# Streaming decoder weights to eight cores: neighbouring 1 MB ring tiles fetched by one 2 MB transfer

## The chip, the cores and the metric

The program runs on all 8 cores of one Trainium2 chip. Every core runs the same instructions on its own data, and no core talks to another. The metric is the device time in microseconds of the slowest core. TensorE is called PE in the profile, VectorE is DVE, ScalarE is ACT, GpSimd is POOL, and SyncE is SP; in this kernel SP does little but start transfers.

## What is computed

The reference is one layer (DEPTH = 1) of a decoder trunk on a sequence of 256 tokens of 1024 features in float32. With one layer, the token mixer is the native sparse attention:

```
mod = silu(c) @ ada_w + ada_b                 # six vectors: shift, scale, gate, for mixer and feed-forward
h   = rms_norm(x, w) * (1 + scale) + shift
y   = nsa_mixer(h)                            # q, k, v projections, compressed / selected / window branches, gated
x   = x + gate_m * y
h   = rms_norm(x, w2) * (1 + scale_f) + shift_f
x   = x + gate_f * ((silu(h @ w_gate) * (h @ w_up)) @ w_down)
```

Nearly all bytes are weights: the conditioning matrix `ada_w`, the input projection, `w_out`, and the feed-forward matrices of hidden size 2816.

## The kernel before

A core owns 64 tokens and one half of the output features; four groups of tokens times two halves make eight cores. Keys and values are computed by every core for all 256 tokens, and the feed-forward part is computed for the core's own 64 tokens over all 2816 hidden units. So every core has to read almost all weights once.

**The stream.** The host lays the weights out as one wide array `stream` of 128 partitions, in the order in which they are used. `stream_plan()` (L71) gives that order as a list `PLAN` of 74 tiles: 63 of them are 2048 floats wide (8192 bytes in each of 128 partitions, 1 MB), one (`gates`, number 22) is 384 wide, and the last ten (`down_end`) are 512 wide (256 KB). The tiles go round a ring in SBUF of `NSLOT = 14` slots, `ring[:, n % NSLOT]`, each `SLOT = 2048` floats wide. Neighbouring slots are contiguous in a partition, and neighbouring tiles are contiguous in a row of the array in HBM.

**SP's loop (L290 to L301)** goes through `PLAN` in order. For tile n from 14 on it first waits until the tile that was in the slot (n - 14) has been used up, by one of three counting semaphores: `used` (PE), `mod_used` (DVE), `v_used` (PE). Then it starts the tile's transfer, whose completion adds 16 to the slot's own semaphore `slot_in[n % NSLOT]`. SP's program is in order: a wait for one slot holds back all later transfers.

**The order of the plan.** Tiles 0 to 13 are `mix` 0 to 7 (weights of the first modulation, used by DVE), `ck` 0 to 3 and `v` 0 to 1 (projections, used by PE): mix0, ck0, v0, mix1, mix2, ck1, mix3, mix4, ck2, v1, mix5, mix6, ck3, mix7. Then come ffn_mod 0 and 1 (14, 15), q 0 to 3 (16 to 19), cw1 0 and 1 (20, 21), gates (22), ffn_mod 2 to 6 (23 to 27), gm 0 to 3 (28 to 31), w_out 0 to 3 (32 to 35), ffn_mod 7 (36), gate0 (37 to 40), up0 (41 to 44), gf 0 and 1 (45, 46), gate1 (47 to 50), up1 (51 to 54), down 0 (55), gate2 (56 to 58), up2 (59 to 61), down 1 and 2 (62, 63), down_end 0 to 9 (64 to 73).

**The consumers.** DVE's `modulate` (L525) waits for a tile, multiplies it with the spread conditioning vector in two instructions (L532) and adds one to `mod_used`. For a `mix` tile j it then writes the column factors (L549) and the modulated, transposed input `hT[:, j]` (L552); PE waits for that (`h_ready`) at the head of step j of its projection loop. PE's `arrived` (L728) waits for a tile; all matmuls of the stream from `q` on go through `col_tiles` (L733, its matmul is L737), those of the projection loop through `project` (L761). The feed-forward part goes in three rounds of 512, 512 and 384 hidden columns for each half (`ROUNDS`). In round r, `half_round("gate", r)` and `half_round("up", r)` (L962) run over that round's tiles, `turn_act` (L998, matmul L1003) transposes the activations of the round before, and after round 0 `in_rows` (L912) spreads the output gate `gf`, for which PE waits on DVE's `gf_cols` (copy L706). `down` (L987) multiplies one tile of the last matrix. `down` 0 stands at the head of round 2; `down` 1, `down` 2 and the ten `down_end` come after `turn_act(2)`. Two DVE instructions (L721, L722) and the transfer of the result end the program.

Of the kernel before, what the change touches and what calls it, by code (L numbers as in the profile page):

```python
# [50 lines left out]
SLOT = 2048  # L51
NSLOT = 14
# [18 lines left out]
def stream_plan():  # L71

    plan = []

    for k in range(KD):
        plan += [("mix", k, 2048)]
        plan += [("ck", k // 2, 2048)] if k % 2 == 0 else []
        plan += [("v", k // 4, 2048)] if k % 4 == 0 else []
    plan += [("ffn_mod", n, 2048) for n in range(2)]
    plan += [("q", n, 2048) for n in range(4)]  # L80
    plan += [("cw1", 0, 2048), ("cw1", 1, 2048)]
    plan += [("gates", 0, KD * GATES)]
    plan += [("ffn_mod", n, 2048) for n in range(2, KD - 1)]
    plan += [("gm", n, 2048) for n in range(4)]
    plan += [("w_out", n, 2048) for n in range(4)]
    plan += [("ffn_mod", KD - 1, 2048)]
    for r, n in enumerate(ROUNDS):
        plan += [("down", 0, 2048)] if r == 2 else []
        plan += [(f"gate{r}", j, SLOT) for j in range(16 * n // SLOT)]
        plan += [(f"up{r}", j, SLOT) for j in range(16 * n // SLOT)]  # L90
        plan += [("gf", j, 2048) for j in range(2)] if r == 0 else []
    plan += [("down", n, 2048) for n in range(1, NDOWN)] + [("down_end", n, 512) for n in range(NDOWN_END)]
    return plan


PLAN = stream_plan()
STREAM_AT = [sum(width for _, _, width in PLAN[:n]) for n in range(len(PLAN) + 1)]
PITCH = STREAM_AT[-1] + 64 - STREAM_AT[-1] % 128 + 128
TILE_AT = {(name, n): at for at, (name, n, _) in enumerate(PLAN)}


MODS = ("mix", "ffn_mod", "gm", "gf")
MOD_AT = {tile: at for at, tile in enumerate(tile for tile in TILE_AT if tile[0] in MODS)}
USED_AT = {tile: at for at, tile in enumerate(tile for tile in TILE_AT if tile[0] not in MODS + ("v",))}

# [9 lines left out]
def trunk_kernel(nc, dram):  # L115
    with ExitStack() as ctx:
        def sem(name):
            return ctx.enter_context(nc.semaphore(name))
# [17 lines left out]
        def sb(name, shape):  # L136
            return at(name, shape, region(sized(shape)))

        ring = sb("ring", [P, NSLOT, SLOT])
# [87 lines left out]
        slot_in = [sem(f"slot_in{i}") for i in range(NSLOT)]  # L227
# [33 lines left out]
        def weights_of(name, n):  # L261

            return ring[:, TILE_AT[name, n] % NSLOT, 0:PLAN[TILE_AT[name, n]][2]]

        def done(name):

            return max(at_n for (n, _), at_n in USED_AT.items() if n == name) + 1
# [19 lines left out]
        @block.sync  # L287
        def _(sp):
            sp.dma_start(x_nat[:, 0, :], dram["x_nat"][0:P, :]).then_inc(x_in[0], 16)
            for n, (name, j, width) in enumerate(PLAN):  # L290
                if n >= NSLOT:

                    before = PLAN[n - NSLOT][0:2]
                    if before[0] == "v":
                        sp.wait_ge(v_used, before[1] + 1)
                    elif before[0] in MODS:
                        sp.wait_ge(mod_used, MOD_AT[before] + 1)
                    else:
                        sp.wait_ge(used, USED_AT[before] + 1)
                at = STREAM_AT[n]  # L300
                sp.dma_start(ring[:, n % NSLOT, 0:width], dram["stream"][:, at:at + width]).then_inc(slot_in[n % NSLOT], 16)  # L301
            sp.wait_ge(out_ready, 1)
            sp.dma_start(dram["result"], out_sb[:]).then_inc(out_done, 16)
            sp.wait_ge(out_done, 16)
# [189 lines left out]
        def _(ve):  # L494
# [30 lines left out]
            def modulate(name, n, out, bias_at):  # L525

                at_n = TILE_AT[name, n]
                ve.wait_ge(slot_in[at_n % NSLOT], 16 * (at_n // NSLOT + 1))
                w = weights_of(name, n)
                for a in range(2):  # L530
                    part = w[:, a * D:(a + 1) * D]
                    ins = v.tensor_tensor_reduce(part, part, c_all[:], 1.0, small[:, bias_at + a:bias_at + a + 1],  # L532
                                                 ALU.mult, ALU.add, out[:, a:a + 1])
                ins.then_inc(mod_used, 1)

                ve.wait_ge(mod_used, MOD_AT[name, n] + 1)

            def second_modulation(j):
                modulate("ffn_mod", j, ffn_mod[:, j, :], SMALL["b_ffn"].start + 2 * j)
                if j == KD - 1:  # L540
                    v.scalar_tensor_tensor(out=scale[:, 1, :], in0=ffn_mod[:, :, 0], scalar=1.0, in1=sm("w_ffn"),
                                           op0=ALU.add, op1=ALU.mult).then_inc(cols_ready, 1)
# [4 lines left out]
            for j in range(KD):  # L547
                modulate("mix", j, mix_mod[:, j, :], SMALL["b_mix"].start + 2 * j)
                link(v.scalar_tensor_tensor(out=scale[:, 0, j:j + 1], in0=mix_mod[:, j, 0:1], scalar=1.0, in1=sm("w_mix")[:, j:j + 1],  # L549
                                            op0=ALU.add, op1=ALU.mult))  # L550
                ve.wait_ge(xn_turned, j + 1)
                v.tensor_scalar(hT[:, j, 0:SEQ], bank[TURN_BANK[j % 2]][:, 0:SEQ], scale[:, 0, j:j + 1], mix_mod[:, j, 1:2],  # L552
                                ALU.mult, ALU.add).then_inc(h_ready, 1)
                if j == 4:
                    ve.wait_ge(own_copied, 1)
                    v.tensor_scalar(xn_own[:], x_own[:], root_own[:], None, ALU.mult).then_inc(own_ready, 1)
# [125 lines left out]
            for n in range(4):  # L682
                modulate("gm", n, gm_col[:, 2 * n:2 * n + 2], SMALL["b_gm"].start + 2 * n)
# [41 lines left out]
        def _(pe):  # L725
            t = nc.tensor

            def arrived(name, n):  # L728
                at_n = TILE_AT[name, n]
                pe.wait_ge(slot_in[at_n % NSLOT], 16 * (at_n // NSLOT + 1))  # L730
                return weights_of(name, n)

            def col_tiles(out, lhs, rhs, first, last):  # L733
# [44 lines left out]
            for k in range(KD):  # L778
                pe.wait_ge(h_ready, k + 1)
                if k + 2 < KD:  # L780
                    turn_x(k + 2)
                if k == KD - 1:

                    pe.wait_ge(own_ready, 1)
                    for q in range(NBLK):
                        last = t.transpose(bank[TURN_BANK[0]][:, q * P:(q + 1) * P], xn_own[:, q * P:(q + 1) * P], ident[:])
                    last.then_inc(own_turned, 1)
                w = arrived("ck", k // 2)
                c0 = (k % 2) * D
                project(k, w[:, c0:c0 + 512], C)  # L790
                last = project(k, w[:, c0 + 512:c0 + D], K)
                if k % 2:
                    last.then_inc(used, 1)
                w = arrived("v", k // 4)
                if k == 0:

                    pe.wait_ge(own_copied, 1)
                c0 = (k % 4) * 512
                last = project(k, w[:, c0:c0 + 512], V)
                if k % 4 == 3:  # L800
                    last.then_inc(v_used, 1)
# [14 lines left out]
            for n in range(4):  # L816
                w = arrived("q", n)
                for kk in range(2):
                    k = 2 * n + kk
                    last = col_tiles(bank[Q_BANK], hT[:, k, SEQ:SEQ + TQ], w[:, kk * D:(kk + 1) * D], k == 0, k == KD - 1)  # L820
                last.then_inc(used, 1)
                if n == 1:

                    pe.wait_ge(c_copied, TT)
                    for block_n in range(3):
                        turn_c(block_n)
                if n == 2:
                    turn_c(3)
# [24 lines left out]
            w = arrived("gates", 0)  # L853
# [89 lines left out]
            for n in range(4):  # L943
# [4 lines left out]
                w = arrived("w_out", n)  # L948
# [13 lines left out]
            def half_round(name, r, b):  # L962

                n = ROUNDS[r]
                slot = TILE_AT[f"{name}{r}", 0] % NSLOT
                there, freed = 0, 0
# [154 lines left out]
```

## Time and profile before

| | us |
|---|---|
| median of the runs before (219.95 to 220.3) | 220.12 |
| the profiled execution | 220.33 |
| its span, core 3 (the slowest, with core 1) | 218.5 |
| spans of cores 0 to 7 | 217.2, 218.5, 217.0, 218.5, 218.4, 217.9, 218.3, 217.6 |
| PE busy, share of the span | 173.1 (79%) |
| DVE busy | 102.6 (47%) |
| ACT busy | 38.7 (18%) |
| POOL busy | 28.6 (13%) |
| HBM read | 70.05 MB, 321 GB/s over the span |

The span runs from the first to the last instruction of one core; the profiled execution took 1.8 us more than its slowest span. Busy times of engines overlap. The trace has one record of every transfer packet, so it shows how much of the time the core's 16 DMA engines moved data. Times of events below are microseconds from the start of the core's span.

### The profile page before, as it was taken

Reading aid. Unit: us, or ns where it says so; the run is one execution under the profiler, and the core shown is the slowest. Engines: PE = TensorE matmul, PEld = TensorE weight load, DVE = VectorE, ACT = ScalarE, POOL = GpSimd, SP = SyncE. Lnnn points to the kernel's source line nnn. Section 1 sums busy time; section 2 is a strip of 40 time slices with the busy share of each in tenths; the row PEclk is TensorE's granted clock in tenths of the full one; section 3 lists DMA queues with packets and bytes.
Section 4 is the critical chain, followed back from the end, with each engine's and each line's share of the span. In section 5 each row is a group of like instructions: output and inputs, shape, how many; then the busy total and the mean of one; then the engine's idle time right before and its main releaser. Section 6 shows DMA issues by size and latency. Waiting matters only on the chain.

```text
span 218.5 us, 2064 instructions; the slowest of 8 cores (217.0 to 218.5 us)
## 1 busy us (share of the span) xinstructions
PE 173.1 (79%) x745; PEld 76.6 (35%) x745; DVE 102.6 (47%) x228; ACT 38.7 (18%) x98; POOL 28.6 (13%) x52
## 2 busy tenths in 40 slices
PE   0238999999999839598596895699988786688894
PEld 0102544444444239453234432233312113233441
DVE  0229859085388978547998992204701001010101
ACT  2220100000025102354797202201002000010000
POOL 7029000007932311000000000100000000000000
PEclk9995999999999997857959699598888888888887
DMA  6899999999999999999999999999999999999980
GB/s 145 269 318 330 348 342 345 339 337 351 343 339 349 325 340 340 321 331 319 339 345 343 337 349 334 340 345 346 336 349 343 339 325 325 312 349 339 299 312 31
DMA packets 11243, 70.33 MB, mean 322 GB/s; under 512 B 1248, under 2 KB 1632, under 8 KB 3168
## 3 DMA queue, kind: packets, MB, share of 16 engines
q1 hardware_dynamic: 10944, 69.54, 94.3%
q10 hardware_dynamic: 288, 0.65, 1.0%
q8 instruction: 6, 0.10, 0.2%
q14 instruction: 5, 0.04, 0.1%
HBM read 70.05 MB, written 0.13 MB: 321 GB/s over the span
## 4 chain that ended last, share of the span: by engine, by line
PE 35%; issue 27%; DMA 25%; DVE 8%; POOL 4%; POOLq 0%; ACT 0%; DVEq 0%
DMA ring<-stream 25%; PE bank L761 17%; PE bank L737 10%; DVE blocks L585 3%; PE bank L835 2%; POOL root L345 2%; DVE ring L532 2%; PE bank L772 2%; PE bank L755 1%; DVE hT L561 1%; PE bank L857 1%; DVE var L570 1%; DVE k_nat L591 1%; PE bank L959 1%; PE bank L845 0%
## 5 line engine op out<-in xcount | busy, mean ns | idle before, releaser
L532 DVE CUSTOM_DVE_ANT_0 ring<-ring,c_all,small 128x1024 f32<-128x1024 f32 x44 | 55.0, 1288 | 22.9 <-DMA ring<-stream 22.8
L737 PE MATMUL bank<-ring,h2T 128*64 128x512 f32 (+1 forms) x192 | 49.6, 662 | 9.3 <-DMA ring<-stream 8.7
L761 PE MATMUL bank<-ring,hT 128*128 128x512 f32 x96 | 42.4, 592 | 0.0
L737 PEld LDWEIGHTS bank<-ring,h2T 128*64 128x64 f32 x192 | 14.8, 156 | 40.9 <-issue 21.0
L761 PEld LDWEIGHTS bank<-ring,hT 128*128 128x128 f32 x96 | 17.7, 190 | 19.6 <-issue 19.6
L345 POOL TENSOR_TENSOR root<-var,minus_half 128x2 f32<-128x2 f32 (+4 forms) x5 | 6.4, 1277 | 79.0 <-DVE var L693 45.4
L879 PE MATMUL bank<-kT,qz 128*128 128x512 f32 x16 | 13.7, 979 | 1.1 <-DVE negmax L645 1.1
L737 PE MATMUL bank<-ring,actT 128*64 128x256 f32 x88 | 13.0, 445 | 1.6 <-DVE act_f L715 0.9
L710 DVE SCALAR_TENSOR_TENSOR sg<-th,bank 128x512 f32<-128x512 f32 (+1 forms) x3 | 1.9, 641 | 24.1 <-ACT th L485 24.1
L365 POOL TENSOR_SCALAR bias<-dist,small 128x256 f32<-128x256 f32 x8 | 8.3, 1033 | 27.9 <-PE bank L755 27.9
L744 PE MATMUL bank<-c_diag,ones 128*128 128x512 f32 x4 | 3.4, 1004 | 9.7 <-DVE c_diag L513 9.7
L715 DVE SCALAR_TENSOR_TENSOR act_f<-sg,bank 128x512 f32<-128x512 f32 (+1 forms) x3 | 1.9, 643 | 19.3 <-PE bank L737 19.2
L485 ACT ACTIVATE th<-bank 128x512 f32<-128x512 f32 (+1 forms) x3 | 1.7, 562 | 51.3 <-PE bank L737 51.3
L426 ACT ACTIVATE prob<-prob,negmax 128x256 f32<-128x256 f32 x16 | 8.0, 500 | 10.8 <-DVE negmax L645 10.8
L737 PEld LDWEIGHTS bank<-ring,actT 128*64 128x64 f32 x88 | 6.5, 153 | 8.3 <-DMA ring<-stream 3.8
L395 ACT ACTIVATE kcv<-bank 128x1024 f32<-128x1024 f32 x2 | 1.9, 1022 | 40.6 <-PE bank L761 40.6
L835 PE MATMUL bank<-ring,blocks 128*64 128x128 f32 x64 | 5.4, 348 | 4.5 <-DVE blocks L585 4.5
L585 DVE TENSOR_TENSOR blocks<-bank,small 64x512 f32<-64x512 f32 (+1 forms) x8 | 7.8, 977 | 0.7 <-PE bank L811 0.6
L890 PE MATMUL bank<-ident,prob 128*128 128x128 f32 x32 | 5.9, 314 | 2.8 <-ACT pt L439 2.7
L645 DVE CUSTOM_DVE_ANT_0 prob<-bank,bias 128x256 f32<-128x256 f32 x16 | 6.2, 422 | 3.5 <-PE bank L879 3.4
L737 PE MATMUL bank<-ring,hT 128*64 128x512 f32 x32 | 7.5, 602 | 0.0
L737 PE MATMUL bank<-ring,oT 128*64 128x512 f32 x32 | 7.3, 595 | 0.0
(164 smaller groups left out, 153.5 us busy)
## 6 DMA issues: line engine op xcount, KB each, us to landing
ring<-stream SPq DMA_DIRECT2D x63, 1024.0 KB, 28.8
ring<-stream SPq DMA_DIRECT2D x10, 256.0 KB, 21.4
x_nat<-x_nat SPq DMA_DIRECT2D x1, 512.0 KB, 6.2
x_nat<-x_nat ACTq DMA_DIRECT2D x1, 512.0 KB, 12.5
ring<-stream SPq DMA_DIRECT2D x1, 192.0 KB, 25.0
result<-out_sb SPq DMA_DIRECT2D x1, 128.0 KB, 1.7
small<-small ACTq DMA_DIRECT2D x1, 121.0 KB, 6.8
```

The costliest lines, as they stand in the source:

```text
L345: g.tensor_tensor(root[0:parts, w], var[0:parts, w], minus_half[0:parts, 0:w.stop - w.start], ALU.pow).then_inc(root_ready, 1)
L365: g.tensor_scalar(bias[:, m, :], dist[:], slope, None, ALU.mult)
L426: s.activation(prob[:, m % 4, br, :], prob[:, m % 4, br, :], ACT.Exp, bias=negmax[:, m, br:br + 1], scale=-1.0, accum_out=den[:, m, br:br ...
L532: ins = v.tensor_tensor_reduce(part, part, c_all[:], 1.0, small[:, bias_at + a:bias_at + a + 1], ALU.mult, ALU.add, out[:, a:a + 1])
L585: last = v.tensor_tensor(dst, src, spread(spread(pos, 1, count), 1, G), ALU.add)
L645: v.tensor_tensor_reduce(prob[:, m % 4, br, :], bank[S_BANK[m % 2]][:, br * SEQ:(br + 1) * SEQ], bias[:, m, :], 1.0, HUGE, ALU.add, ALU.mi ...
L737: ins = t.matmul(out[TQ * ct:TQ * ct + TQ, 0:n], lhs, rhs[:, ct * n:(ct + 1) * n], start=first, stop=last)
L761: last = t.matmul(bank[banks[tt]][:, :], hT[:, k, tt * P:(tt + 1) * P], w, start=(k == 0), stop=(k == KD - 1))
L772: t.matmul(bank[2][TQ * ct:TQ * ct + TQ, :], select[:, tt, TQ * ct:TQ * ct + TQ], x_nat[:, tt, TILE * ct:TILE * ct + TILE], start=(tt == 0 ...
L835: ins = t.matmul(bank[5][TQ * kv:TQ * kv + TQ, 0:P], blocks[:, kv, l, :], w1[kv][:, l * P:(l + 1) * P], start=(l == 0), stop=(l == STRIDE ...
L879: t.matmul(bank[S_BANK[m % 2]][:, :], qz[:, hp, i, :], kT[:, i // 2].rearrange("p b n -> p (b n)"), start=True, stop=True).then_inc(s_read ...
L890: last = t.transpose(bank[PT_BANK[m % 2]][:, to:to + P], prob[:, m % 4, br, kt * P:(kt + 1) * P], ident[:])
```

## The change

Tiles are paired by their number in the plan: an even tile n and the odd tile n + 1 are a pair if both are 2048 wide. That makes 31 pairs; tile 23 (`ffn_mod` 2) stays alone because its neighbour 22 (`gates`) is narrow, and the ten `down_end` tiles stay alone. Since 14 is even, both tiles of a pair always lie in neighbouring slots. SP goes through the plan as before and makes the same waits, but at the first tile of a pair it starts nothing; after the waits of the second it starts one transfer of both tiles, with `max_dma_last_dim=4 * SLOT` (8192). The transfer counts on the semaphore of the first tile's slot only, so `modulate` and `arrived` wait for that semaphore, with a count (`LANDINGS`) of the transfers that have landed on it. Nothing else changes: same bytes, same instructions on the compute engines, same order.

```diff
+PAIRED = [n for n in range(0, len(PLAN) - 1, 2) if PLAN[n][2] == SLOT and PLAN[n + 1][2] == SLOT]
+FIRST_OF = [n - 1 if n - 1 in PAIRED else n for n in range(len(PLAN))]
+LANDINGS = [16 * len({FIRST_OF[m] for m in range(FIRST_OF[n] % NSLOT, FIRST_OF[n] + 1, NSLOT) if FIRST_OF[m] == m})
+            for n in range(len(PLAN))]
...
                 at = STREAM_AT[n]
-                sp.dma_start(ring[:, n % NSLOT, 0:width], dram["stream"][:, at:at + width]).then_inc(slot_in[n % NSLOT], 16)
+                if n in PAIRED:
+                    continue
+                if FIRST_OF[n] == n:
+                    sp.dma_start(ring[:, n % NSLOT, 0:width], dram["stream"][:, at:at + width]).then_inc(slot_in[n % NSLOT], 16)
+                else:
+
+                    slot = (n - 1) % NSLOT
+                    sp.dma_start(ring[:, slot:slot + 2, :].rearrange("p s w -> p (s w)"), dram["stream"][:, at - SLOT:at + SLOT],
+                                 max_dma_last_dim=4 * SLOT).then_inc(slot_in[slot], 16)
...
-                ve.wait_ge(slot_in[at_n % NSLOT], 16 * (at_n // NSLOT + 1))
+                ve.wait_ge(slot_in[FIRST_OF[at_n] % NSLOT], LANDINGS[at_n])
...
-                pe.wait_ge(slot_in[at_n % NSLOT], 16 * (at_n // NSLOT + 1))
+                pe.wait_ge(slot_in[FIRST_OF[at_n] % NSLOT], LANDINGS[at_n])
```

## Rows read from the trace of the kernel before

**Rows 1.** The page's 40 equal slices of the span (5.46 us each)

```profile
PEclk9995999999999997857959699598888888888887
DMA  6899999999999999999999999999999999999980
GB/s 145 269 318 330 348 342 345 339 337 351 343 339 349 325 340 340 321 331 319 339 345 343 337 349 334 340 345 346 336 349 343 339 325 325 312 349 339 299 312 31
```

**Rows 2.** The page's DMA queues and issues (KB each, median us to landing)

```profile
q1 hardware_dynamic: 10944, 69.54, 94.3%
...
ring<-stream SPq DMA_DIRECT2D x63, 1024.0 KB, 28.8
```

**Rows 3.** The chain of work that ended last: start us, us, what

```profile
157.91 33.10 DMA ring<-stream
...
191.23 20.75 DMA ring<-stream
...
212.03 3.37 PE bank L737 x20
```

**Rows 4.** The one transfer issued between 66.0 and 66.4 us (tile 23)

```profile
ring<-stream SPq DMA_DIRECT2D x1, 1024.0 KB, 15.4
```

**Rows 5.** SP's issue instructions, 40 to 60 us: duration ns min/median/max

```profile
L301 SPq DMA_DIRECT2D ring<-stream x7: 327/471/565, 44.7 to 53.7; - x7
```

**Rows 6.** Timeline around mix5, mix6, hT5: start us, us, instruction, idle before

```profile
43.91 1.28 DVE L532 CUSTOM_DVE_ANT_0 ring<-ring,c_all,small 128x1024 f32<-128x1024 f32 x1 [5.57 <-DMA ring<-stream]
...
46.64 0.54 DVE L552 TENSOR_SCALAR hT<-bank,scale,mix_mod 128x256 f32<-128x256 f32 x1
...
47.85 1.29 DVE L532 CUSTOM_DVE_ANT_0 ring<-ring,c_all,small 128x1024 f32<-128x1024 f32 x1 [0.67 <-DMA ring<-stream]
...
50.09 10.47 PE L761 MATMUL bank<-ring,hT 128*128 128x512 f32 x24
```

**Rows 7.** Timeline of DVE around gf1 (tile 46)

```profile
153.42 1.28 DVE L532 CUSTOM_DVE_ANT_0 ring<-ring,c_all,small 128x1024 f32<-128x1024 f32 x1 [0.61 <-DMA ring<-stream]
...
155.95 0.29 DVE L706 COPY gf_rep<-gf_col 128x256 f32<-128x256 f32 x1
```

**Rows 8.** Timeline of PE around gf and gate1

```profile
156.39 0.76 PE L912 MATMUL bank<-ident,gf_rep 128*64 128x128 f32 x8
...
159.90 2.33 PE L737 MATMUL bank<-ring,h2T 128*64 128x512 f32 x8 [0.65 <-DMA ring<-stream]
162.64 2.33 PE L737 MATMUL bank<-ring,h2T 128*64 128x512 f32 x8 [0.41 <-DMA ring<-stream]
```

**Rows 9.** Windows: us, busy (x) by engine (first row: PE alone), PEclk, DMA share, GB/s

```profile
95.00:101.00 6.00, 5.97 (x13) 0.50 1.00 335
...
157.00:180.00 23.00, 18.89 (x71) 4.79 (x67) 1.25 (x2) 1.47 (x3) 0.00 (x0) 0.81 1.00 340
...
206.50:208.90 2.40, 2.37 (x18) 1.54 (x20) 0.00 (x0) 0.00 (x0) 0.00 (x0) 0.81 1.04 355
```

**Rows 10.** Timeline of the tail, core 3

```profile
197.09 2.60 PE L737 MATMUL bank<-ring,h2T 128*64 128x384 f32 x12 [1.03 <-DMA ring<-stream]
...
200.18 2.59 PE L737 MATMUL bank<-ring,h2T 128*64 128x384 f32 x12 [0.50 <-DMA ring<-stream]
...
202.87 0.55 DVE L715 SCALAR_TENSOR_TENSOR act_f<-sg,bank 128x384 f32<-128x384 f32 x1 [8.11 <-PE bank L737]
...
204.03 2.33 PE L737 MATMUL bank<-ring,actT 128*64 128x256 f32 x16
...
206.53 4.96 PE L737 MATMUL bank<-ring,actT 128*64 128x256 f32 x36 [0.17 <-DMA ring<-stream]
212.03 3.34 PE L737 MATMUL bank<-ring,actT 128*64 128x256 f32 x20 [0.54 <-DMA ring<-stream]
```

**Rows 11.** Timeline of PE in the tail, core 1

```profile
200.52 2.59 PE L737 MATMUL bank<-ring,h2T 128*64 128x384 f32 x12 [0.53 <-DMA ring<-stream]
...
212.00 3.34 PE L737 MATMUL bank<-ring,actT 128*64 128x256 f32 x20 [0.34 <-DMA ring<-stream]
```

## The prediction, made before the changed kernel was run

> **What bounds the kernel now.** I read the page's slices first. The DMA line is at nine tenths or more from the third slice to the 38th, with about 340 GB/s under it, while no compute engine is like that throughout [rows 1]. The queue that carries the stream holds 69.54 of the bytes and 94.3% of the time of the 16 engines [rows 2]. Second the chain of waits, from its end: 20 last matmuls, 20.75 us of stream, 33.10 us of stream [rows 3]. The reader is to see that from 157.9 us on the kernel ends when the stream lets it. Before that the transfers ran beside the compute without a break, so nothing done on PE or DVE before 157 moves the end, unless it leaves PE so late that it can't catch up. Third, does the stream itself ever stop for want of a free slot? The windows show DMA shares of 0.99 to 1.00 [rows 9], and the transfer with the shortest time from issue to landing still took 15.4 us [rows 4], where the median is 28.8 [rows 2]. A tile lands every 3.1 us (197.09 to 200.18, rows 10), so even at its thinnest the queue held some four tiles ahead of the new one. So two things can change the time: the rate of the stream, and what is left to do on PE when its last bytes have landed.
>
> **The change, part by part.**
>
> *Issues.* 31 issues of some 0.47 us on SP go, 14.6 us of SP in all [rows 5]. Nothing waits for them: behind SP are only the stream and the result, and the queue is 15.4 us deep at its thinnest [rows 4]. Cost and gain 0; if that cover were gone, each issue on the path would give back 0.47 us.
>
> *Release in pairs.* A pair starts when both slots are free, so its first half starts later, its second half not later than before. That costs only if the queue runs dry between; 15.4 us of cover [rows 4] against a later start that is at most SP's wait for the second slot. I take 0.
>
> *Rate of the stream.* Same bytes, same 8192-byte packets from the same rows. No row has a 2 MB transfer, so I bound it: the slices reach 351 GB/s, and the weakest up to the 37th is 312 [rows 1]; over longer windows it is 335 and 340 [rows 9]. The nearest row on transfer size is the window from 206.5 us on, in which the first 256 KB tiles, with 2048-byte packets, land: 355 GB/s [rows 9]. Four times as many completions for a byte cost nothing that shows there, so half as many should gain nothing. I take 0, and 1.5% (335 against 340) either way for the range: 200 us of stream times 1.5% is 3 us.
> The Trainium skill ("DMA: Bandwidth & Descriptors", section "Bandwidth") would have larger transfers faster, 341 GB/s at 1 MB and 425 at 16 MB on a core alone, and its page "HBM Reference" (section "Specifications") caps a core beside its neighbour at about 358. By that the stream would gain up to a twentieth; by the 256 KB row, nothing.
>
> *The first half waits for the second.* 31 tiles are seen 3.1 us later. Place by place:
>
> Front. mix5 and mix6 are tiles 10 and 11, so mix5 is seen at 47.85 and not 43.91. From arrival to the end of hT5 took 46.64 + 0.54 - 43.91 = 3.3 us, which gives 51.1; PE began step 5 at 50.09 [rows 6]. PE is 1.0 us late from here. Of the other first halves, mix2 and mix3 would come with tiles 5 and 7, which by 3.1 us a tile back from tile 10 landed near 28.4 and 34.6; with 3.3 us for DVE they are ready at 31.7 and 37.9, and PE's steps 2 and 3 began, at 5.2 us a step back from 50.09, near 34.5 and 39.7. mix1, 4, 6 and 7 are second halves and don't move. Through the attention nothing waits for a tile of the ring, and the 1.0 us reaches the feed-forward part.
>
> gf. gf1 (46) now comes with gate1 tile 0 (47). Tile 46 landed by 153.42 and tile 48 by 159.90, so 47 by about 156.7 [rows 7, 8]. DVE needs 155.95 + 0.29 - 153.42 = 2.8 us for it: gf_rep is there at 159.5, not 156.2. PE, which comes to it at 156.39 + 1.0 = 157.4, waits 2.1 us: a new wait. Then L912 (0.76) and the eight matmuls of tile 47 (2.33) bring it to 162.6, and the next pair (48, 49) lands at 162.64 [rows 8]. Hidden, to the tenth. If it weren't, each pair gives room back: PE was idle 4.1 us of the 23 from 157 on [rows 9], and two tiles take 4.7 us in the 6.2 us of a pair.
>
> Tail. up2 tiles 1 and 2 (60, 61) are seen together at 200.18. Their 24 matmuls take 2 x 2.59 = 5.2 us: 205.4, where before the last 12 ended at 202.77. From there to the first matmul of down 1 (act_f, transposes) it took 204.03 - 202.77 = 1.3 us: 206.6. The pair down 1, down 2 (62, 63) lands with tile 63 at 206.53, so it isn't what is late. Now 16 + 16 + 40 = 72 matmuls are left, at 4.96 / 36 = 0.138 us each 9.9 us: 216.5, against 212.03 + 3.34 = 215.4 before [rows 10]. That is +1.1 on core 3. Before, down 1 was done in the time in which down 2 landed; now its 16 matmuls stand in the backlog, 2.2 us, and fill first the 1.1 us of gaps that PE had from 206.53 on (8.84 us for 56 matmuls of 0.138). Core 1, with the same span, is seen at 200.52: 205.7, 207.0, 216.9 against 215.34 before, +1.6 [rows 11]. Bounds: 0 if the backlog is worked off before the last tile lands; 72 at the 2.33 / 16 = 0.146 us of a lone tile gives +0.6 more. I take +1.4 for the slowest core.
>
> *Sum.* 0 + 0 + 0 + 1.4 on the profiled execution's 220.33 (span 218.5): 221.7. The median of the runs is 0.2 lower, 220.12; forecast 221.5.
>
> **The rivals.** A change within 2% either way is about what a measurement of this kernel can tell from none.
>
> (a) *The stream gets faster.* For: it is the bound, and its 335 to 340 GB/s lie below the 355 to which this core can go [rows 9]. Against: that 355 is reached with small transfers, and the engines show no gaps between large ones (share 0.99 to 1.00). At 355 for 338, 200 us lose 9.6 us: 221.5 - 9.6 = 211.9. Half of it gives 216.7. Chance 0.10, half of it beyond 2%. This is what the skill's rule on transfer size would bring.
>
> (b) *The tail is hidden.* The last tiles land a little later in relation to PE, or PE works off its backlog at more than the rate taken, so that the last tile still ends it: 220.1, no change. For: the matmuls need 9.9 us from 206.6 and the last tile was taken up in the last burst from 212.03 on, so a stream 1 to 2 us later, or matmuls a tenth faster, would do; against: 72 matmuls at 0.138 from 206.6 end after the stream on the two slowest cores. Chance 0.12.
>
> (c) *PE's clock in the tail.* Slower. The granted clock was 0.81 in the tail and from 157 on, and 0.50 (1.2 GHz) in a stretch in which PE had been busy without gaps, 95 to 101 us [rows 9]. Pairs make PE's work come in bursts, and the last burst of some 16 us has no gap. If 0.50 falls on the backlog, its 9.9 us become 9.9 x 0.81 / 0.50 = 16.0: 221.5 + 6.1 = 227.6. It decides (over 2%) from 3.0 us more on, a mean granted clock under 0.62 there. Against: 0.81 held for all of the stretch from 157 on, and the busy share over it doesn't change. Chance 0.06.
>
> (d) *The ring starves the stream.* With seven places of 2 MB in place of fourteen, a late release holds back two tiles. Place: tiles 23 to 25, issued when only 15.4 us were queued [rows 4]. Every us without a queued packet costs one us; the 1.0 us by which PE is late there takes the queue to 14.4. It would have to lose 14 us before the first is lost. Chance 0.03; with a loss of 18 us the time is 221.5 + 3.6 = 225.1, which is where it decides.
>
> (e) *The cap isn't in bytes*, and each row goes as one 16 KB packet. Then the stream's packets fall to some 7,000 and below in place of staying at 10,944 [rows 2]; as 2048-byte packets ran no slower than 8192-byte ones [rows 9], the time would be that of the forecast, and it is counted in it.
>
> **How the numbers follow.** Forecast with (e) 0.69, (a) 0.10, (b) 0.12, (c) 0.06, (d) 0.03. The range starts at 218.6, 3 us of stream rate below the forecast's 221.5, which takes in (b) and the weakest part of (a); it ends at 224.2, the lone-tile rate (+0.6) with 2.1 of the 3 us of stream rate on top, since both bounds at once are unlikely. Outside are most of (a), (c) and (d). Faster by over 2% (below 215.7): half of (a), 0.05. Slower by over 2% (above 224.5): (c), half of (d) and a little of the forecast's upper end, 0.08. Within 2%: 0.87.
>
> **What would show it.** 31 issues of 2048 KB and one of 1024 on the page, and 10,944 packets as before. PE about 1 us late at step 5; a wait of PE at L912 for gf_rep near 157 to 159.5, which the chain doesn't hold; PE's waits for the stream half as many, about twice as long, two tiles a burst; from 206.6 on no wait of PE for the stream at all, the last matmul at 216.5 or later, and the chain ending in some 70 matmuls of L737 rather than in 20. The stream still ends in the 39th slice's place, around 213 to 215 us [rows 1]. Wrong if the slices show over 345 GB/s throughout, or a DMA share under nine tenths between 20 and 205 us, or a granted clock under 0.7 in the tail.

## The result, and the profile after

The changed kernel took 220.87 us (median of 43 runs, 220.03 to 222.7) against 220.13 us for the one before, measured beside it. The ratio is 1.0033 with a 95% interval of 1.0021 to 1.0045: no difference by the 2% that a verdict asks for, but slower, by some 0.7 us. One of its 44 executions, and two of the twelve of `uncapped` below, ran in a slower state of the chip and are left out. The profiled execution took 221.2 us, its slowest core, core 5, 219.3.

The page's queue and issue lines answer to [rows 2] (packets, MB, share; then KB and us to landing):

```profile
q1 hardware_dynamic: 10448, 69.54, 93.6%
...
ring<-stream SPq DMA_DIRECT2D x31, 2048.0 KB, 31.1
ring<-stream SPq DMA_DIRECT2D x10, 256.0 KB, 22.1
ring<-stream SPq DMA_DIRECT2D x1, 1024.0 KB, 15.0
```

31 pairs, one lone wide tile, ten narrow ones, as the change says. The packets fell by 496 = 31 x 16: the queue's count holds a completion record for each of the 16 engines of a transfer, and 31 transfers are gone. The page also says how many packets lie under 8 KB, and that tells the descriptor size: 11,243 - 3,168 = 8,075 full ones before, 10,746 - 2,672 = 8,074 after. The descriptors are 8192 bytes still.

The end of the chain of waits (start us, us, what), which answers to [rows 3]:

```profile
164.69 35.57 DMA ring<-stream
...
200.30 4.98 PE bank L750 x24
...
206.59 9.64 PE bank L750 x72
```

Before, the chain went from 20.75 us of stream to 20 matmuls. Now the stream leaves it at 200.3, and from there PE alone carries it: 24 matmuls of up2, the activation, and 72 matmuls of the last matrix without a gap. The matmul's line in the file is now L750, where it was L737. The same in the timeline of PE, core 5, against [rows 10]:

```profile
200.30 4.96 PE L750 MATMUL bank<-ring,h2T 128*64 128x384 f32 x24 [1.56 <-DMA ring<-stream]
205.97 0.62 PE L1016 MATMUL bank<-ident,act_f 128*128 128x128 f32 x3 [0.71 <-DVE act_f L728]
206.52 9.68 PE L750 MATMUL bank<-ring,actT 128*64 128x256 f32 x72
```

And the place around gf and gate1, DVE and then PE, against [rows 7, 8]:

```profile
157.10 1.28 DVE L545 CUSTOM_DVE_ANT_0 ring<-ring,c_all,small 128x1024 f32<-128x1024 f32 x1 [3.76 <-DMA ring<-stream]
...
159.63 0.29 DVE L719 COPY gf_rep<-gf_col 128x256 f32<-128x256 f32 x1
...
160.07 1.12 PE L925 MATMUL bank<-ident,gf_rep 128*64 128x128 f32 x8 [4.90 <-DVE gf_rep L719]
160.95 8.21 PE L750 MATMUL bank<-ring,h2T 128*64 128x512 f32 x24
...
169.41 2.33 PE L750 MATMUL bank<-ring,h2T 128*64 128x512 f32 x8 [0.25 <-DMA ring<-stream]
```

PE waits 4.9 us for `gf_rep`, and it costs nothing: after it the 24 matmuls of tiles 47 to 49 run in one piece and end 0.25 us before the next pair is there. It was close, because they ran at a low clock (0.63 of the full one from 160.0 to 169.2 us): 8.21 us, where core 2 took 6.74. The wait isn't wholly new either: in the kernel before, core 5 waited 0.9 us here, cores 2 and 4 waited 4.1 and 3.1 us; over the eight cores the mean went from 1.4 to 2.3 us.

Where did the 0.7 us come from? Every tile's landing is in the trace, so two sums can be made over the eight cores of each profiled execution: when the last tile landed, and what came after it.

| mean of 8 cores, us | before | after |
|---|---|---|
| last landing of the stream | 213.89 | 212.74 |
| end of the span | 217.92 | 218.06 |
| between them | 4.03 | 5.32 |

So two changes of about the same size go against each other: the stream ended 1.2 us earlier, and what follows it grew by 1.3 us. The first was not forecast; the second was (1.4 us, for the slowest core, on which it grew by 1.5). Each column is one execution. The experiments take both apart.

### The profile page after: what moved, and what is told of

It is laid out like the page before. It is cut to its first block, busy times and chain, and to the rows that moved or that the text cites. A ratio compares the mean times of both kernels' runs of the same rounds, so it can differ in the third digit from the quotient of the medians.

```text
span 219.3 us, 2057 instructions; the slowest of 8 cores (217.4 to 219.3 us)
## 1 busy us (share of the span) xinstructions
PE 171.5 (78%) x745; PEld 77.3 (35%) x745; DVE 102.8 (47%) x228; ACT 38.7 (18%) x98; POOL 30.3 (14%) x52
## 2 busy tenths in 40 slices
DMA packets 10746, 70.32 MB, mean 321 GB/s; under 512 B 752, under 2 KB 1136, under 8 KB 2672
## 3 DMA queue, kind: packets, MB, share of 16 engines
q1 hardware_dynamic: 10448, 69.54, 93.6%
## 4 chain that ended last, share of the span: by engine, by line
DMA 48%; PE 23%; DVE 19%; issue 3%; ACT 2%; SPq 2%; POOL 2%; DVEq 0%
DMA ring<-stream 48%; DVE ring L545 10%; PE bank L750 8%; PE bank L774 5%; PE bank L892 3%; DVE blocks L598 3%; PE bank L848 2%; SPq L313 2%; POOL root L358 2%; DVE prob L658 1%; ACT prob L439 1%; DVE hT L574 1%; PE bank L870 1%; PE bank L941 1%; DVE var L583 1%
## 5 line engine op out<-in xcount | busy, mean ns | idle before, releaser
L750 PE MATMUL bank<-ring,h2T 128*64 128x512 f32 (+1 forms) x192 | 51.9, 699 | 7.1 <-DMA ring<-stream 6.5
L750 PEld LDWEIGHTS bank<-ring,h2T 128*64 128x64 f32 x192 | 16.5, 166 | 39.3 <-issue 26.0
L892 PE MATMUL bank<-kT,qz 128*128 128x512 f32 x16 | 12.6, 908 | 0.9 <-DVE negmax L658 0.9
L750 PE MATMUL bank<-ring,actT 128*64 128x256 f32 x88 | 12.0, 438 | 0.0
L439 ACT ACTIVATE prob<-prob,negmax 128x256 f32<-128x256 f32 x16 | 8.0, 499 | 10.8 <-DVE negmax L658 10.8
L750 PEld LDWEIGHTS bank<-ring,actT 128*64 128x64 f32 x88 | 7.1, 157 | 4.9 <-issue 0.9
L903 PE MATMUL bank<-ident,prob 128*128 128x128 f32 x32 | 5.4, 296 | 3.6 <-ACT pt L452 3.5
L750 PE MATMUL bank<-ring,hT 128*64 128x512 f32 x32 | 7.5, 602 | 0.4 <-DMA ring<-stream 0.4
L750 PE MATMUL bank<-ring,oT 128*64 128x512 f32 x32 | 7.3, 595 | 0.0
```

Source lines behind the costliest of these rows:

```text
L439: s.activation(prob[:, m % 4, br, :], prob[:, m % 4, br, :], ACT.Exp, bias=negmax[:, m, br:br + 1], scale=-1.0, accum_out=den[:, m, br:br ...
L750: ins = t.matmul(out[TQ * ct:TQ * ct + TQ, 0:n], lhs, rhs[:, ct * n:(ct + 1) * n], start=first, stop=last)
L892: t.matmul(bank[S_BANK[m % 2]][:, :], qz[:, hp, i, :], kT[:, i // 2].rearrange("p b n -> p (b n)"), start=True, stop=True).then_inc(s_read ...
L903: last = t.transpose(bank[PT_BANK[m % 2]][:, to:to + P], prob[:, m % 4, br, kt * P:(kt + 1) * P], ident[:])
```

## The experiments

Each run is compared with the kernel before on the same chip in the same session. The first four ran on a chip where that took 220.16 us, the next four where it took 220.34, the last four where it took 223.59; ratios, not times, carry over.

### One pair, or the tail without pairs

In all three, only the list of pairs is changed.

```diff
-PAIRED = [n for n in range(0, len(PLAN) - 1, 2) if PLAN[n][2] == SLOT and PLAN[n + 1][2] == SLOT]
+PAIRED = [... and n < 60]      # tail_single: 29 pairs, tiles 60 to 63 single
+PAIRED = [... and n == 60]     # only_60: up2 1 and 2 alone are a pair
+PAIRED = [... and n == 62]     # only_62: down 1 and 2 alone are a pair
```

> Tiles 60 to 63 come by single transfers again, all pairs below 60 stay (29 pairs). Theory T (the loss sits in the tail, where up2 1 and 2 and down 1 and 2 are seen together and 72 matmuls stand behind): the tail's cost goes, PE waits for the stream again between 206 and 213 us, the last matmul follows the last landing by 0.7 us. Together with the stream's end, which on the mean of the eight cores came 1.2 us earlier with pairs than without (212.7 against 213.9 us), this makes the kernel faster than before by 0.5 to 1.2 us: ratio to before 0.995 to 0.998. Rival F (the loss sits at the front or at gf, where first halves come late): ratio stays at 1.003. Rival N (the earlier end of the stream was scatter): ratio 1.000.

> One pair only, tiles 60 and 61 (up2 1 and 2). Theory T: the whole tail cost comes back by this pair alone, since 72 matmuls stand behind up2 2: 9.7 us from about 206.6 on, ratio 1.004 to 1.007 (no gain of the stream with one pair). If the costs of the two pairs added up, this one alone would cost about half of it, 1.002 to 1.003. Rival F: 1.000.

> One pair only, tiles 62 and 63 (down 1 and 2). Theory T: down 1 waits until 206.5 us where it began at 204.0, and the same 72 matmuls then stand in a row: again the whole tail cost, ratio 1.004 to 1.007, although the changed kernel's trace shows this pair on time for PE on seven cores. If each pair held its own share, 1.002 to 1.003. Rival F: 1.000.

Measured: tail_single 1.0003 (0.9986 to 1.002); only_60 1.0124 (1.0101 to 1.0146); only_62 1.0103 (1.0072 to 1.0134).

Either pair alone brings at least the whole tail cost, so the two don't add; that was expected, and its reason can be read in the timelines. only_60, PE of core 7, and then the window over the first of its lines (us, PE busy, granted clock, DMA share, GB/s):

```profile
200.40 6.27 PE L750 MATMUL bank<-ring,h2T 128*64 128x384 f32 x24 [3.62 <-DMA ring<-stream]
...
207.93 9.68 PE L750 MATMUL bank<-ring,actT 128*64 128x256 f32 x72
```

```profile
200.00:207.00 7.00, 6.27 (x24) 0.66 0.99 324
```

only_62, PE of core 0:

```profile
200.01 2.16 PE L750 MATMUL bank<-ring,h2T 128*64 128x384 f32 x12 [0.93 <-DMA ring<-stream]
202.88 0.55 PE L1016 MATMUL bank<-ident,act_f 128*128 128x128 f32 x3 [0.71 <-DVE act_f L728]
205.80 10.72 PE L750 MATMUL bank<-ring,actT 128*64 128x256 f32 x72 [2.38 <-DMA ring<-stream]
```

In the first, down 1 waits for PE, which is still at up2. In the second, PE is done with up2 and its transposes by 203.4 and stands idle for 2.4 us until down 2 has landed too. Both arrive at the same place: 72 matmuls in a row, from 204 to 208 us on over the eight cores. In the changed kernel both causes are there at once, and only the later one counts.

The cost is larger than theory T had it: 1.0 to 1.2% where 0.4 to 0.7% was expected, and more than that of the kernel with all pairs, whose stream also ended earlier. It isn't a matter of the slowest core alone. The mean of all cores over the timed runs is 217.5 us for the kernel before, 219.5 for only_60 and 219.3 for only_62, so the typical core loses 1.8 to 2.1 us. The traces show a low clock of PE in what exceeds the forecast. In the changed kernel the 24 matmuls behind the pair (60, 61) took 4.96 us and the last 72 took 9.68 us, on all eight cores. In only_60 the 24 took 5.7 to 6.8 us on seven cores (6.27 us at a granted clock of 0.66 above); only core 6 kept its clock:

```profile
198.01 4.96 PE L750 MATMUL bank<-ring,h2T 128*64 128x384 f32 x24 [2.93 <-DMA ring<-stream]
```

In only_62 the 72 matmuls were slow on all eight: 10.99 us on cores 6 and 7, and 9.3 to 10.8 us on the other six, which had come to them at the full clock, where 72 take 7.99 us (core 2 of only_60). What PE did before is the difference between the kernels: it had waited 2.1 to 4.7 us in only_60, 2.1 to 2.9 us in only_62, and 0.2 to 1.6 us in the changed kernel, where the earlier pair (58, 59) keeps it busy for longer. So a single late pair brought the tail and a low clock on top; all pairs together brought the tail alone. That is read from the traces; no run changes the wait alone. Between the last landing and the end lie 6.0 us in only_60 and 5.8 in only_62 on the mean of the cores, against 5.3 in the changed kernel and 4.0 before.

tail_single missed theory T's 0.995 to 0.998, by little, and the miss says something. Its stream ended at 212.7 us on the mean, as in the changed kernel, and the time between that and the end of the span went back from 5.3 to 4.5 us. But not on every core: it was 3.9 to 4.0 us on cores 0 to 4, and 5.1 to 5.5 on cores 5, 6 and 7. PE of core 3, then of core 5, the slowest:

```profile
210.85 3.29 PE L750 MATMUL bank<-ring,actT 128*64 128x256 f32 x20 [0.21 <-DMA ring<-stream]
...
193.83 3.90 PE L750 MATMUL bank<-ring,h2T 128*64 128x384 f32 x12 [2.34 <-DMA ring<-stream]
...
198.34 6.53 PE L750 MATMUL bank<-ring,h2T 128*64 128x384 f32 x32
...
206.14 9.68 PE L750 MATMUL bank<-ring,actT 128*64 128x256 f32 x72
```

and the window over the first of core 5's lines (us, PE busy, granted clock, DMA share, GB/s):

```profile
193.80:197.80 4.00, 3.97 (x13) 0.55 0.99 340
```

The line of core 3 is the form that the tail should have, with a wait for the stream before the last 20. On core 5 the 12 matmuls at the head of the burst of the pair (58, 59) took 3.90 us in place of 2.59, at a granted clock of 0.55, that is, mostly at 1.2 GHz. PE was 1.3 us late from there, the slack was gone, and 72 matmuls stood in a row until the end although all tiles of the tail came singly. Cores 6 and 7 show the same (3.65 and 3.83 us), and no other core does: the three cores with the slow burst are the three with the long end.

Rival F doesn't explain only_60 and only_62, which have no early pair at all and lose most. Rival N, that the earlier end of the stream was scatter, forecast the 1.000 that tail_single measured, and the times don't exclude it: over the timed runs the mean of the cores is 217.2 us against 217.5 before; 0.3 us is all that they show. What speaks against N is that three profiles with early pairs have their last landing at 212.7, 212.7 and (`uncapped`, below) 211.2 us, and the three without at 213.9, 213.4 and 213.7.

### The size of the descriptors

```diff
-                    sp.dma_start(..., max_dma_last_dim=4 * SLOT).then_inc(slot_in[slot], 16)
+                    sp.dma_start(...).then_inc(slot_in[slot], 16)
```

> The changed kernel without max_dma_last_dim: each row of a pair goes as one 16384-byte descriptor instead of two of 8192. If the size of descriptors from 8 KB on doesn't matter to the stream: ratio to before 1.003 as for the changed kernel, packets down by 3968 to about 6480. If the halved number of descriptors speeds the stream: ratio under 1.000, the stream's end 1 us or more earlier. If longer descriptors make the engines uneven: slower than 1.006.

Measured: 0.9974 (0.9955 to 0.9993), the only form in this document with the compute in it whose interval lies below the kernel before, by 0.6 us. The queue's line on its page shows the larger descriptors:

```profile
q1 hardware_dynamic: 6480, 69.54, 94.1%
```

10,448 - 3,968 = 6,480. The stream's last landing was at 211.2 us on the mean of the cores, 1.5 us before that of the changed kernel. So the cap is in bytes and does what it says; and leaving it out is a little better, in this run, which is to be compared with the changed kernel through the ratios alone, as the two were timed in different sessions.

### The stream by itself

Is it the stream that likes larger transfers? Here all compute is left out; SP alone remains and frees a slot by the landing of its tile.

```diff
+            for first, run in groups:                        # run = 1, 2 or up to 4 wide neighbours
+                for m in range(first, first + run):
+                    if m >= NSLOT:
+                        slot, value = landed_of[m - NSLOT]
+                        sp.wait_ge(slot_in[slot], value)
+                sp.dma_start(ring[...], dram["stream"][...], max_dma_last_dim=4 * SLOT).then_inc(slot_in[slot], 16)
```

> The stream by itself: PE, DVE, ACT and POOL compute nothing, the result is a constant, SP starts the same 74 tiles in the same order and reuses a slot as soon as its last tile has landed. Single transfers. Theory S (larger transfers load the stream itself a little faster): this form is the slowest of the four, the stream's end near 212 to 214 us, since 63 transfers of 1 MB run at 3.08 us each. Rival X (the earlier end of the stream in the kernels with pairs comes from less interference by the compute engines or from issue order): all forms of the stream alone end within 0.3 us of each other.

> The stream by itself, wide neighbours in pairs, 8192-byte descriptors, as in the change. Theory S: 0.6% faster than the single form, about 1.2 us less. Rival X: same within 0.3 us.

> The stream by itself, up to four wide neighbours in one transfer (4 MB; 2 MB where the end of the ring cuts a group), 8192-byte descriptors. If a fixed cost for each transfer is what the pairs save (1.2 us for 31 transfers fewer, 0.04 us each), some 14 transfers fewer than in the paired form give 0.5 to 0.6 us more. Rival X: same within 0.3 us.

> The stream by itself, in pairs, each row of a pair as one 16384-byte descriptor. If the number of descriptors counts (the full kernel with these ended its stream 1.5 us before that with 8192-byte ones, on the mean of eight cores): 1.2 to 1.8 us less than the paired form. If that was scatter: same within 0.3 us.

| | time, us | ratio to the kernel before | last landing, mean of 8 cores, us |
|---|---|---|---|
| stream_1 | 217.58 | 0.9879 (0.9862 to 0.9897) | 212.1 |
| stream_2 | 217.69 | 0.9889 (0.985 to 0.9927) | 211.6 |
| stream_4 | 216.59 | 0.9844 (0.9809 to 0.988) | 212.0 |
| stream_2_uncapped | 218.09 | 0.9897 (0.9864 to 0.9931) | 211.9 |

Theory S doesn't carry the 1.2 us. Alone, the stream takes the same time within what four or five runs can tell, in transfers of 1, 2 or 4 MB and with descriptors of 8 or 16 KB: the intervals overlap, and the last landings lie within 0.6 us. That is more than the 0.3 us of rival X, and the 4 MB form has the lowest time, by 1.0 us; so a gain of up to half a percent isn't excluded. The run also gives the floor: all the compute of the kernel before costs 2.8 us on top of the stream alone (220.34 - 217.58).

But beside the compute there is a difference. The window from 158 to 200 us, core 7 of each (for the kernel before the columns are PE busy, granted clock, DMA share, GB/s; for the stream alone there is no PE):

```profile
158.00:200.00 42.00, 32.74 (x140) 0.81 0.99 336
```

The same window in only_60, single transfers but for one pair (PE had come to the feed-forward part late on this core and so has more matmuls here):

```profile
158.00:200.00 42.00, 38.78 (x174) 0.81 1.00 332
```

In tail_single, the same chip and session:

```profile
158.00:200.00 42.00, 33.19 (x140) 0.76 0.99 341
```

In stream_1, single transfers without compute:

```profile
158.00:200.00 42.00, 1.00 0.99 339
```

As means of the eight cores: before 336, only_60 335, only_62 333; after 342, tail_single 341, uncapped 344; the stream alone 341 single, 342 in pairs. From 60 to 100 us it is the same: 334 to 335 with single transfers, 339 to 342 with pairs, 339 for the single stream alone. From 20 to 60 and from 100 to 150 us single transfers and pairs of 8 KB descriptors lie together, at 339 to 343. So in these sessions single transfers lost about 2% of their rate in two of the four stretches while PE and DVE worked, and pairs didn't. That fits the 1.2 us: not a faster stream, but one less disturbed. What in the compute slows the single transfers is open; no run here separates PE's reads from DVE's, or the moments of the issues, and the last four runs, below, don't show it again.

The Trainium skill ("DMA: Bandwidth & Descriptors", section "Bandwidth") has 341 GB/s for a transfer of 1 MB and 425 for 16 MB, on a core alone. With a deep queue and eight cores at work no such step showed between 1, 2 and 4 MB: the stream alone ran at 339 to 345 on every core from 158 to 200 us. The Trainium skill ("HBM Reference", section "Specifications (TRN2)") puts a core's share at about 358; the highest mean of the cores seen here over 40 us or more is 345.

### Pairs only where PE has time

The last four asked whether the gain can be had without the bursts. The first leaves tiles 46, 47 and 60 to 63 single, the second all from tile 46 on; the other two are the same with the cap left out.

```diff
+PAIRED = [... and n not in (46, 60, 62)]   # gf_single, gf_single_16k
+PAIRED = [... and n < 46]                  # front_pairs, front_pairs_16k
```

> The changed kernel with tiles 46, 47 and 60 to 63 single (28 pairs, 8192-byte descriptors). Without the pair (gf1, gate1 0) PE shouldn't wait 3 to 5 us for gf_rep at the head of round 1, and its 24 matmuls after it don't come in one burst. Theory G (that wait with its burst made some cores of the kernel with a single tail late, by a low clock in the burst): ratio to before 0.995 to 0.998. Rival B (bursts of the other pairs of the feed-forward part are enough for the low clock): as the kernel with only the tail single, 1.000.

> Pairs only below tile 46, that is up to the last up0 tile, which PE reaches with tiles in reserve (23 pair starts at most); from gf1 on all single. Theory B: PE's clock and bursts in the feed-forward part are those of the kernel before, and the stream gains only in its first 150 us, where the pairs gained 0.4 of their 1.2 us: ratio 0.997 to 0.999, stream's end near 213.5 us on the mean. If the stream gains as much as with all pairs: 0.995.

> As the one before, with 16384-byte descriptors for the pairs. The full kernel with such descriptors was at 0.997 where the changed kernel was at 1.003. If longer descriptors give the stream 1 us or more: 0.992 to 0.996. If not (the stream alone shows nothing of them): as the one before within 0.2%.

> Tiles 46, 47 and 60 to 63 single, all other wide tiles paired with 16384-byte descriptors. If the gain of the long descriptors (0.6% in the full kernel) and that of the single tail (1.4 us between the last landing and the end) add up: ratio 0.988 to 0.993, stream's end near 211.3 us, the last matmul under 1 us behind it. If the long descriptors' gain was scatter: 0.996 to 0.999.

Measured: gf_single 1.0022 (1.0002 to 1.0042), front_pairs 1.002 (0.9997 to 1.0043), front_pairs_16k 0.9996 (0.9972 to 1.002), gf_single_16k 1.001 (0.9984 to 1.0035).

None reached what was expected; they can't be told from the kernel before or lie just above it. Theory G isn't tested cleanly, because the wait at `gf_rep` didn't go: it lasted 2.0 to 4.5 us on four cores of gf_single and 3.5 to 4.8 us on four of front_pairs, where gf1 comes singly too. Against it stands core 4 of gf_single, the slowest, which came to `gf_rep` without a wait and was late all the same. The form of the tail did come back. front_pairs, core 1, its slowest:

```profile
215.04 3.23 PE L750 MATMUL bank<-ring,actT 128*64 128x256 f32 x20 [0.26 <-DMA ring<-stream]
```

gf_single, core 4, its slowest:

```profile
186.84 3.64 PE L750 MATMUL bank<-ring,h2T 128*64 128x512 f32 x8 [1.81 <-DMA ring<-stream]
...
199.42 3.40 PE L750 MATMUL bank<-ring,h2T 128*64 128x384 f32 x12 [2.16 <-DMA ring<-stream]
...
211.66 8.77 PE L750 MATMUL bank<-ring,actT 128*64 128x256 f32 x72
```

With pairs left in the feed-forward part (54, 58) bursts again met a low clock, 8 matmuls in 3.64 us in place of 2.33, and the tail again stood in a row on that core: rival B. With none there (front_pairs) the tail is as before on all cores (3.8 to 3.9 us from the last landing to the end), and the profile's mean last landing was 216.9 us, 0.7 us before that of gf_single. That it still isn't faster than the kernel before says that pairs in the first 150 us bring the end forward by nothing that this chip shows.

Nor do pairs keep a higher rate here. From 158 to 200 us gf_single and gf_single_16k, which have pairs there, ran at 336 and 338 GB/s on the mean of the cores, front_pairs and front_pairs_16k, which have none, at 335 and 336; and from 20 to 60 us, where all four have pairs, they ran at 328 to 333, below any run of the sessions before. There is no profile of the kernel before on this chip, so how much of the 1.2 us of stream it would have shown is open, and the gain of the stream by pairs stands on the two earlier sessions alone. The long descriptors gave 0.2 and 0.1% here against their 8 KB forms, with intervals that overlap; on the mean of the cores over the timed runs they are 0.9 and 0.6 us earlier (220.2 and 220.4 against 221.1 and 221.0 us, 220.7 before). The sign is that of the full kernel each time.

## Why the prediction was right, point by point

The time, 220.87 us, lies in the forecast's range and 0.6 us under its 221.5. Of the steps:

*Issues and release in pairs, 0.* Right. The transfer of tile 23 took 15.0 us from issue to landing, where it was 15.4 [rows 4], and the DMA share stayed at 0.99 and over. A stronger test stands in the same trace: on core 0 of the changed kernel the feed-forward part began at 148.4 us and not near 138, with a granted clock of 0.80 from 60 to 90 us and 0.73 from 90 to 137 us, where core 3 had 0.94 and 0.78; its last matmul still ended by 214.8. Some 10 us of delay before that part left no trace in the end.

*Rate of the stream, 0.* This step missed: the stream ended 1.2 us earlier in the profiles (342 for 336 GB/s from 158 to 200 us). The bounds of 3 us either way held it. The row it reasoned from was also weaker than it looked: 355 GB/s is one core over 2.4 us, and the eight cores of the kernel before have 313 to 357 in that window, 339 on the mean, no more than the 1 MB tiles. That larger transfers gain nothing was right for the stream alone, within 0.6 us, as the four runs of it show, and wrong for the stream beside compute in the first sessions.

*Front, 1.0 us late at step 5.* Mis-sized. Core 5, DVE and PE there, against [rows 6]:

```profile
46.58 1.28 DVE L545 CUSTOM_DVE_ANT_0 ring<-ring,c_all,small 128x1024 f32<-128x1024 f32 x1 [5.32 <-DMA ring<-stream]
...
49.96 0.41 PE L768 MATMUL bank<-ident,xn 128*128 128x128 f32 x2 [0.29 <-DVE hT L565]
```

The wait is where it was put, on DVE's `hT`, but 0.3 us long: the pair landed at 46.6 on this core and not at 47.85. It is hidden, as said.

*gf, a new wait of 2.1 us.* The place and the time at which `gf_rep` is there were right (159.9 for 159.5); the wait was 4.9 us because PE came to it earlier, at 155.2. On core 3, from whose rows it was forecast, it was 1.9 us. Hidden, as said.

*Tail, +1.1 to +1.6.* Right in its mechanism and its durations: 24 matmuls in 4.96 us (5.2 said) and 72 in 9.68 us (9.9), on all eight cores. On core 5 the moments agree too, the pair seen at 200.3 (200.18), down 1 from 206.52 (206.6), the last ending at 216.2 (216.5), but that is luck: they were worked out for core 3, and the other seven cores saw the pair between 198.3 and 199.2 us; core 3 was done at 214.4, 1.0 us earlier than before. The mean of the cores grew by 1.3 us behind the last landing. Taken by itself, in only_60 and only_62, the cost is larger than the forecast's tail, because the low clock came on top: 1.8 to 2.1 us on the mean of the cores of the timed runs and 2.2 to 2.9 us on the median time.

*Sum.* 1.4 was forecast and 0.7 measured. The stream's 1.2 us, entered as 0, takes back most of the tail; that the net loss is 0.7 and not 0.1 fits a slowest core that is further from the mean (219.3 against 218.1 in the profile; 218.5 against 217.9 before). So the total lies close to the forecast in part by luck: a gain and a spread of the cores, neither of them forecast, went against each other. (The lower end of the range, 3 us below 221.5, is 218.5 and not 218.6.)

*The rivals.* (b), a hidden tail, fell with the chain. (a), a faster stream, came true by an eighth of its 9.6 us. (c), a low clock in a burst, is real but in the changed kernel came elsewhere: over the last 9.7 us the granted clock was 0.81 as before, but it was 0.65 over the burst of the pair (56, 57), whose 20 matmuls took 5.48 us on cores 2, 5 and 7 (4.17 on core 5 of tail_single). Core 5, PE and then the windows:

```profile
187.78 5.48 PE L750 MATMUL bank<-ring,h2T 128*64 128x384 f32 x20 [1.93 <-DMA ring<-stream]
193.73 2.59 PE L750 MATMUL bank<-ring,h2T 128*64 128x384 f32 x12 [0.47 <-DMA ring<-stream]
...
187.00:193.50 6.50, 5.48 (x20) 1.89 (x20) 0.00 (x0) 0.00 (x0) 0.00 (x0) 0.65 1.01 342
206.50:216.20 9.70, 9.70 (x73) 5.77 (x72) 0.00 (x0) 0.49 (x1) 0.00 (x0) 0.81 0.49 165
```

In place of 6 us the low clock made the burst 1.3 us longer, and here it cost nothing: each of the three cores still waited 0.2 to 0.6 us for the next pair. Where no slack is left behind the burst, as in tail_single, only_60 and only_62, it does cost. (d) didn't come. (e) is settled by the count of packets, though the count to compare with was wrong: the forecast had 10,944 unchanged, which leaves out the 496 completion records.

## What to carry to other kernels

When a kernel ends with its stream, ask what is left to do when the last wide transfer lands, not how many transfers there are: joining two tiles puts the work of the first behind the landing of the second, and for the last pairs nothing comes after to hide it. One late pair costs at least as much as several, since they fill the same gap, so leaving only some of the tiles near the end single gains nothing. Where each core's end is a race between a stream and a backlog, bursts are the second cost: pairing makes PE wait for longer and then work without a gap, most of the bursts behind a wait of two to five microseconds near the end ran at a low clock here, and the slowest of eight cores sets the time.

## What was not expected of the hardware

- From 158 to 200 us single 1 MB transfers lost about 2% of their rate beside the compute (333 to 336 GB/s) and paired ones did not (341 to 344), while alone both ran at 341 to 342. On the chip of the last four runs pairs ran at 336 and 338 and single transfers at 335 and 336.
- A kernel with one late pair was slower than one with all 31 (1.010 and 1.012 against 1.003): behind a wait of 2.1 to 4.7 us PE's last bursts ran at a low clock on fifteen of sixteen cores, behind one of 0.2 to 1.6 us on none of eight.
- 2 MB and 4 MB transfers gave the stream alone no clear gain over 1 MB (0.5% at most) with a queue that is never empty.
- The feed-forward part began 10 us apart on two cores of one execution (138.3 us on core 3, 148.4 us on core 0, with the clocks above), and their spans ended within 0.4 us (217.5, 217.9).
